# Two-layer diffusion trunk on eight cores: layer 0's first projections from scaled x, with the shift added later as columns

## The chip, the cores and the metric

One Trainium2 chip, all eight cores, one launch. The cores exchange nothing while they run: each holds 768 tokens and reads all the weights itself. The metric is the device time of the slowest core in microseconds.

## The reference, cut to what matters

Two layers; each is a mixer and an MLP, both behind an RMSNorm and a modulation by a condition vector. Only the entry of layer 0 is touched by the change:

```python
sh1, sc1, g1, sh2, sc2, g2 = silu(cond) @ w_mod + b_mod        # six vectors of 1024 per condition
h = rms_norm(x, norm1) * (1 + sc1) + sh1
q, k, v, g, u, z = split(h @ w_in)                             # 512, 512, 1024, 1024, 512, 512 columns
o, s_fin = bidir_retention(q, k * 128**-0.5, v, log_gamma, s0) # masks and decays exp(n * log_gamma)
ret_out = silu(g) * rms(o)
gm_out = gelu(u) * (spatial(norm(gelu(z))) + gmlp_b)
x = x + g1 * (concat(ret_out, gm_out) @ w_out)
h = rms_norm(x, norm2) * (1 + sc2) + sh2
x = x + g2 * (relu(h @ w1) ** 2 @ w2)
```

Layer 1 has a gated convolution in place of retention and gating. Each core holds tokens of up to two conditions: tokens 0 to 511 take condition 0 and tokens 512 to 767 take condition 1. Four cores hold one half of a long sequence each, and read its other half (the "foreign" x, 512 tokens) only to form keys and values and from them the retention state at the seam; the other four run the same program on zeros there.

## The kernel before, in words

The program is written engine by engine, with semaphores by hand; each engine runs its own list in order. Activations lie transposed, channels on partitions and tokens along the free axis: `xT` and `hT` are 8 chunks of 128 channels by 768 tokens. A projection is made in two column groups (512 and 256 tokens) over the 8 chunks, into PSUM banks; `claim` makes TensorE (PE) wait for the last reader of a bank.

**Weights.** GpSimd (POOL) loads all weights in an order written out in `weight_stream` (L85), in pieces of 1 MB in bf16, into a ring of eight slots (L337 to L363). Piece i is issued when piece i-3 has landed and, once the slots are used up, when its slot's old piece has been used (`free_order`). Slot 7 is lent to `hoN`, the foreign h. In the same list POOL raises six variances to the power -1/2 for the gating (L361), behind the first fifteen loads.

**The front.** Squares of x (L943) and a product with ones (L394) give the RMS; `xr` is x times it (L1332). Four pieces of `w_mod` are multiplied by the condition as 32 matmuls of two columns each (L404): scale and shift for channels 0 to 511, then for 512 to 1023. VectorE (DVE) adds the bias (L1276) and forms 1 + scale (L1313), and ScalarE (ACT) and DVE write `hT` = xr * Amod + shift (L978, L1341). Between the two halves ACT and DVE make the four decay masks in turn (L987, L1355, L1358), one head after the other through one buffer. ACT then makes the query decays (L992). PE multiplies q's weights with chunks 0 to 3 and, after the second half of hT, chunks 4 to 7 (L448 to L459); "warmers" (`keep_warm`, L434) are matmuls of ones whose result nobody reads.

**Behind it**, in PE's order (L498 to L670): keys k in four units, turned by transposes (L475) as they come, u in four units with the statistics of the foreign x between them (L483), keys and values of the foreign tokens, tile by tile (`ko`, `vo`, L517), each followed by products into the state (L542), then z in six groups (L645), v in twelve groups with scores, outputs and spatial gating between them, and g. SyncE (SP) loads the foreign x (L319), the state at the seam (L322) and `gbB` (L323).

Of the kernel before, what the change touches and what calls it, by code (L numbers as in the profile page):

```python
# [10 lines left out]
D = 1024  # L11
# [3 lines left out]
NSLOT = 8  # L15
INFLIGHT = 3
# [68 lines left out]
def weight_stream():  # L85

    s = [("mod", 0, 1, 0), ("mod", 0, 0, 0), ("in0", 0, IN0["q"]), ("mod", 0, 1, 1), ("mod", 0, 0, 1)]
    s += [("in0", 0, IN0[p]) for p in ("k", "u", "v0", "v1", "z", "g0")]
# [23 lines left out]
    free = [s[0], s[1], s[3], s[4]] + [("in0", 0, IN0[p]) for p in ("q", "u", "k")] + ["lent"]  # L112
    free += [("in0", 0, IN0[p]) for p in ("z", "v0", "v1")]
# [7 lines left out]
def _build(nc, counts):  # L121
# [41 lines left out]
    ring = [sb(f"ring{i}", [128, 4096], BF16) for i in range(NSLOT)]  # L163
    ident = sb("ident", [128, 128])
# [24 lines left out]
    pos["at"] = at_tq  # L189
    kso = sb("kso", [128, 2, 512], BF16)  # L190
    vo = sb("vo", [128, 2, 1024], BF16)
# [17 lines left out]
    qdT = sb("qdT", [128, 2, 4, 512], BF16)  # L209
    ksc = sb("ksc", [128, 6, 2, 512], BF16)  # L210
# [6 lines left out]
    pos["at"] = at_u + 6144  # L217
    kf = sb("kf", [128, 2, NT])

    pos["at"] = at_qk  # L220
# [8 lines left out]
    xo = sb("xo", [128, 2, 8, 256])  # L229
    triT = sb("triT", [128, 384])  # L230
# [5 lines left out]
    sqo = sb("sqo", [128, 8, 256], BF16)  # L236
# [8 lines left out]
    Sin_now = sb("Sin_now", [128, 8, 256], BF16)  # L245
    pos["at"] = at_S
# [36 lines left out]
    where = {"lent": NSLOT - 1}  # L283
    fill = {}
    for i, key in enumerate(stream):
        s = i if i < NSLOT - 1 else where[free_order[i - NSLOT + 1]]
        where[key] = s
        fill[key] = sum(1 for k in stream[:i] if where[k] == s) + 1
# [18 lines left out]
    def sp_program(sp):  # L307
# [12 lines left out]
        sp.wait_ge(*ve.at("mask", 3))  # L320
        sp.wait_ge(*ac.at("qdec"))
        sp.dma_start(out=SinF[:, :, :], in_=s0[:, :, :]).then_inc(*ld["s0"].up(0, by=16))  # L322
        sp.dma_start(out=gbB[:, :, :], in_=gb_d[:, :, :]).then_inc(*ld["gb"].up(0, by=16))  # L323
# [13 lines left out]
    def pool_program(pool):  # L337
        def load(i):
# [5 lines left out]
            if i >= NSLOT - 1:  # L344
                old = free_order[i - NSLOT + 1]
                pool.wait_ge(*(ve if old[0] == "mod" and old[1:3] in MOD_ROWS else mm).at("piece", old))
            kind, l, *rest = stream[i]
# [4 lines left out]
        for i in range(15):  # L352
            load(i)
            if i == 11:
                pool.dma_start(out=wsT[:, :, :], in_=gws[:, :, :]).then_inc(*ld["gws"].up(0, by=16))
# [10 lines left out]
    def pe_program(pe):  # L366
# [48 lines left out]
        def standing(p, key, m, b):  # L415

            w = piece(("in0", 0, IN0[p]))
            for gi in (1, 0):
                a, b_, c = GRPS[gi]
                claim(b + gi)  # L420
                group(PS[b + gi][:, 0:b_ - a], [(w[:, k, m % 4 * 128:(m % 4 + 1) * 128], hT[:, k, a:b_]) for k in range(8)]
# [15 lines left out]
        for half in range(2):  # L437
            keep_warm((5, 7)[half], (6, 10)[half])
            modulation(0, 1, half, 6)
            keep_warm((5, 7)[half], (4, 16)[half])  # L440
            modulation(0, 0, half, 7)
            keep_warm((5, 6)[half], (20, 5)[half])
# [5 lines left out]
            for k in range(4 * half, 4 * half + 4):  # L448
                pe.wait_ge(*ac.at("h", 0, k))
                pe.wait_ge(*ve.at("h", 0, k))  # L450
                for m in range(4):
                    wt = w[:, k, m * 128:(m + 1) * 128]
                    inst = pe.matmul(PS[4 + m // 2][:, m % 2 * 256:m % 2 * 256 + 256], wt, hT[:, k, 512:768], start=(k == 0 and m % 2 == 0),  # L453
# [3 lines left out]
                    inst = pe.matmul(PS[m][:, :], wt, hT[:, k, 0:512], start=(k == 0), stop=(k == 7))  # L457
                    if k == 7:
                        inst.then_inc(*mm.up("q", m, 0))  # L459
        mm.mark("piece", ("in0", 0, IN0["q"]))  # L460
        for m in range(4):
            readers[m] = [ac.at("qT", m)]
            readers[4 + m // 2] = [ac.at("qTB", m)]


# [1389 lines left out]
```

## Time and profile before

| | |
|---|---|
| time, median of three runs | 662.69 us (662.53 to 663.21) |
| the profiled execution | 665.61 us; its slowest core, core 7, spans 664.6 us |
| the other cores | 660.5 to 664.4 us, mean granted clock of TensorE 0.981 to 0.991 |
| busy share of core 7: PE, DVE, ACT, POOL | 94%, 56%, 47%, 7% |
| DMA | 93.04 MB written, mean 140 GB/s |

The profiled execution is core 7 of that one run; all times of the rows are microseconds from the start of its span. Durations of matmuls include the way through the array, so that of two matmuls in a row the second starts before the first one's end; for the pace of a group one takes the start of the next.

### The profile page before, as it was taken

The numbers are of one execution on the slowest core, as the hardware profiler recorded it, in microseconds if no ns is written. First come the engines' busy times: TensorE is split into PE (matmuls) and PEld (weight loads), VectorE is DVE, ScalarE is ACT, GpSimd is POOL, SyncE is SP. The second block draws the span as 40 slices with busy tenths as digits, with TensorE's granted clock in tenths as the row PEclk, the third lists the DMA queues.
The fourth block names the chain that finished last, engine by engine and source line by source line (L and its number), as shares of the span: only waits on it lengthen the run. The fifth ranks groups of instructions, "written<-read, shape, count | busy, mean of one in ns | idle before, by whom it ended". The sixth has DMA issues, their size and how long they took to land.

```text
span 664.6 us, 12270 instructions; the slowest of 8 cores (660.5 to 664.6 us)
## 1 busy us (share of the span) xinstructions
PE 625.1 (94%) x4207; PEld 373.3 (56%) x4207; DVE 369.2 (56%) x782; ACT 312.5 (47%) x563; POOL 45.3 (7%) x87
## 2 busy tenths in 40 slices
PE   0789999999899999999999999999999999999994
PEld 0245644567556655666566666666556566444583
DVE  0374543854735476666996115988857666312134
ACT  0746754466515497776121114333668777411011
POOL 1000011100101000000000000010000000000000
PEclk9999999999989999999999999999999999999998
DMA  8999999826999995693999999899955487640013
GB/s 233 155 169 205 226 178 153 148 103 117 179 166 171 172 167 111 101 167 69 159 170 170 172 172 172 152 167 173 166 109 98 95 126 136 107 77 1 0 63 129
DMA packets 18877, 93.04 MB, mean 140 GB/s; under 512 B 2432, under 2 KB 6912, under 8 KB 9216
## 3 DMA queue, kind: packets, MB, share of 16 engines
q0 software_dynamic: 11088, 78.78, 71.1%
q1 hardware_dynamic: 7728, 13.47, 6.3%
q8 instruction: 35, 0.57, 0.3%
q14 instruction: 26, 0.21, 0.1%
HBM read 164.73 MB, written 6.29 MB: 257 GB/s over the span
## 4 chain that ended last, share of the span: by engine, by line
PE 85%; DMA 7%; DVE 3%; issue 3%; ACT 1%; DVEq 0%; SPq 0%; POOL 0%; ACTq 0%; POOLq 0%
PE ps L725 53%; PE ps L377 16%; PE ps L907 13%; DMA ring<-l_w_mod 5%; DMA xT<-xin 2%; DVE bst L1426 1%; PE ps L457 1%; DVE xT L1669 0%; PE ps L395 0%; PE ps L575 0%; PE ps L475 0%; PE ps L453 0%; ACT sqo L1025 0%; PE ps L542 0%; PE ps L394 0%
## 5 line engine op out<-in xcount | busy, mean ns | idle before, releaser
L725 PE MATMUL ps<-hT,ring 128*128 128x512 bf16 (+1 forms) x1408 | 232.5, 327 | 0.5 <-DVE wbias L1600 0.3
L725 PEld LDWEIGHTS ps<-hT,ring 128*128 128x128 bf16 x1408 | 137.6, 98 | 91.1 <-issue 3.0
L1602 DVE TENSOR_TENSOR tq<-ps,rstd 128x256 f32<-128x256 f32 (+1 forms) x160 | 87.0, 555 | 61.3 <-ACT aT L1204 40.1
L1201 ACT ACTIVATE rl<-tq,wbias 128x256 f32<-128x256 f32 (+1 forms) x128 | 76.4, 606 | 28.0 <-DVE tq L1602 26.8
L725 PE MATMUL ps<-aT,ring 128*128 128x512 bf16 (+1 forms) x512 | 84.2, 326 | 0.0
L907 PE MATMUL ps<-aT,ring 128*128 128x512 bf16 (+1 forms) x512 | 83.9, 326 | 0.0
L1296 DVE SCALAR_TENSOR_TENSOR prod<-ring,scB 128x1024 bf16<-128x1024 bf16 x64 | 76.0, 1217 | 0.0
L1189 ACT ACTIVATE hT<-xT,Amod 128x256 bf16<-128x256 f32 (+1 forms) x48 | 26.8, 605 | 90.9 <-DVE xT L1566 90.9
L907 PEld LDWEIGHTS ps<-aT,ring 128*128 128x128 bf16 x512 | 50.1, 98 | 33.5
L725 PEld LDWEIGHTS ps<-aT,ring 128*128 128x128 bf16 x512 | 49.9, 98 | 32.3
L1566 DVE SCALAR_TENSOR_TENSOR xT<-ps,mod,xT 128x256 f32<-128x256 f32 (+1 forms) x48 | 28.6, 614 | 54.9 <-PE ps L725 53.4
L1204 ACT ACTIVATE aT<-rl 128x768 bf16<-128x768 f32 x64 | 54.0, 843 | 5.9
L377 PE MATMUL ps<-hT,ring 128*128 128x256 bf16 (+1 forms) x256 | 46.2, 337 | 0.5 <-DVE Amod L1313 0.5
L1678 DVE SCALAR_TENSOR_TENSOR xT<-ps,mod,xT 128x512 f32<-128x512 f32 (+1 forms) x16 | 9.9, 618 | 62.3 <-PE ps L907 60.2
L377 PEld LDWEIGHTS ps<-hT,ring 128*128 128x128 bf16 x256 | 25.5, 101 | 16.8 <-issue 4.1
L377 PE MATMUL ps<-ring,hT 128*128 128x512 bf16 x144 | 33.5, 379 | 0.0
L350 POOL DMA_DIRECT2D ring<-l_ffn_w x32 | 16.9, 528 | 233.4 <-PE ps L725 147.0
L1254 ACT ACTIVATE tq<-xT 128x512 f32<-128x512 f32 (+1 forms) x12 | 6.3, 522 | 51.2 <-DVE xT L1678 41.6
L394 PE MATMUL ps<-nsq,ones_bf 128*128 128x256 bf16 x22 | 6.8, 308 | 19.3 <-ACT nsq L943 19.3
L725 PE MATMUL ps<-mixT,ring 128*128 128x256 bf16 (+1 forms) x128 | 23.4, 326 | 0.0
L725 PE MATMUL ps<-mix1T,ring 128*128 128x256 bf16 (+1 forms) x128 | 22.3, 337 | 0.6 <-DVE mix1T L1637 0.6
L943 ACT ACTIVATE nsq<-xT 128x768 bf16<-128x768 f32 x20 | 16.3, 831 | 13.6 <-DVE xT L1566 12.7
(150 smaller groups left out, 630.1 us busy)
## 6 DMA issues: line engine op xcount, KB each, us to landing
ring<-l_ffn_w POOLq DMA_DIRECT2D x32, 1024.0 KB, 14.1
ring<-l_w_mod POOLq DMA_DIRECT2D x24, 1024.0 KB, 16.8
ring<-l_w_in POOLq DMA_DIRECT2D x14, 1024.0 KB, 18.6
xT<-xin SPq DMA_DIRECT2D x4, 768.0 KB, 10.2
ns<-Sfp SPq DMA_DIRECT2D x12, 256.0 KB, 2.4
ring<-l_w_out POOLq DMA_DIRECT2D x4, 768.0 KB, 13.0
xo<-xoth SPq DMA_DIRECT2D x2, 1024.0 KB, 19.7
ring<-l_w_out POOLq DMA_DIRECT2D x2, 1024.0 KB, 14.4
```

The lines of the kernel that those rows point to most:

```text
L350: pool.dma_start(out=ring[where[stream[i]]][:, 0:n], in_=src).then_inc(*slot[where[stream[i]]].up(i, by=16))
L377: inst = pe.matmul(out, l, r, start=(i == 0), stop=(i == n - 1))
L725: inst = pe.matmul(PS[b][:, 0:width], w[:, k, m * 128:(m + 1) * 128], rhs(k), start=(first and k == ks[0]), stop=(last and k == ks[-1]))
L907: inst = pe.matmul(PS[b][:, 0:b_ - a], w[:, k, :], aT[:, k, a:b_], start=(k == 0), stop=(k == 31))
L943: act.activation(nsq[:, k % 2, :], xT[:, k, :], AF.Square).then_inc(*ac.up("nsq", n, k))
L1189: act.activation(hT[:, mg, a:b_], xT[:, mg, a:b_], AF.Copy, scale=Amod[:, l * 2 + ni, mg, c:c + 1]).then_inc(*ac.up("h", n, mg, gi))
L1201: act.activation(rl[:, m % 2, a:b_], tq[m % 3][:, a:b_], AF.Relu, bias=wbias[2 * l][:, m, c:c + 1]).then_inc(*ac.up("relu", l, m, gi))
L1204: act.activation(aT[:, m, :], rl[:, m % 2, :], AF.Square).then_inc(*ac.up("a", l, m))
L1296: dve.scalar_tensor_tensor(prod[:, c, :], w[:, j, :], 1.0, scB[:, c, :], OP.mult, OP.mult, accum_out=macc[:, r, j, c:c + 1]).then_inc(*ve. ...
L1566: dve.scalar_tensor_tensor(xT[:, mg, a:b_], PS[pbank[key + (mg,)] + gi][:, 0:b_ - a], mod[l][:, which * 8 + mg, c:c + 1], xT[:, mg, a:b_], ...
L1602: dve.tensor_tensor(out[:, a:b_], PS[b][:, 0:b_ - a], rstd[:, a:b_], OP.mult).then_inc(*ve.up(*sig, gi))
L1678: dve.scalar_tensor_tensor(xT[:, mg, a:b_], PS[(8 * gi + mg) % 6][:, 0:b_ - a], mod[1][:, 40 + mg, c:c + 1], xT[:, mg, a:b_], OP.mult, OP. ...
```

## The change

The first projections q, k and u are made from `hx` = xr * Amod, without the shift. Their shift is the product of the weights with the shift vector, two columns per block (one per condition), made later (`bias_columns`) and added by ACT and DVE when q, k and u get their final form. So the stream brings the scale pieces, q, k and u first and the two shift pieces behind u. `hT`, with its shift, is made later, from x anew (`x_again`, into `xn`), for z, v and g. The foreign x is loaded by POOL behind the fifth piece, as its tile now lies over the masks' inputs. q, k and u lie unfinished in `q0`, `k0`, `uT`; `k0` and `hoN` take three ring slots, so the ring starts with five. The four foreign key tiles come ahead of the value tiles, which go by halves of the value columns, with k's transposes between them.

The diff, cut (`q_out`, `k_out` and `u_out` of ACT and DVE are now plain copies out of PSUM; moved definitions are left out):

```diff
-    s = [("mod", 0, 1, 0), ("mod", 0, 0, 0), ("in0", 0, IN0["q"]), ("mod", 0, 1, 1), ("mod", 0, 0, 1)]
-    s += [("in0", 0, IN0[p]) for p in ("k", "u", "v0", "v1", "z", "g0")]
+    s = [("mod", 0, 1, 0), ("in0", 0, IN0["q"]), ("mod", 0, 1, 1)] + [("in0", 0, IN0[p]) for p in ("k", "u")]
+    s += [("mod", 0, 0, 0), ("mod", 0, 0, 1)] + [("in0", 0, IN0[p]) for p in ("v0", "v1", "z", "g0")]
...
-    free = [s[0], s[1], s[3], s[4]] + [("in0", 0, IN0[p]) for p in ("q", "u", "k")] + ["lent"]
-    free += [("in0", 0, IN0[p]) for p in ("z", "v0", "v1")]
+    free = [s[0], s[2], s[5], s[6]] + [("in0", 0, IN0[p]) for p in ("q", "u")] + ["lent5", "lent6"]
+    free += [("in0", 0, IN0["k"]), "lent7"] + [("in0", 0, IN0[p]) for p in ("z", "v0", "v1")]
...
-        sp.wait_ge(*piece_ready(("mod", 0, 0, 1)))
-        for b in range(2):
-            sp.dma_start(out=xo[:, b, :, :], in_=xoth[b]).then_inc(*ld[f"xo{b}"].up(0, by=16))
...
+        sp.wait_ge(*piece_ready(("in0", 0, IN0["v1"])))
+        sp.wait_ge(*mm.at("u", 3, 0))
         sp.dma_start(out=SinF[:, :, :], in_=s0[:, :, :]).then_inc(*ld["s0"].up(0, by=16))
+        sp.wait_ge(*mm.at("So", 1, 3))
         sp.dma_start(out=gbB[:, :, :], in_=gb_d[:, :, :]).then_inc(*ld["gb"].up(0, by=16))
...
-        for i in range(15):
+        for i in range(5):
             load(i)
+        pool.wait_ge(*ve.at("mask", 3))
+        pool.wait_ge(*ac.at("qdec"))
+        for b in range(2):
+            pool.dma_start(out=xo[:, b, :, :], in_=xoth[b]).then_inc(*ld[f"xo{b}"].up(0, by=16))
+        for i in range(5, 15):
+            load(i)
...
         for half in range(2):
-            keep_warm((5, 7)[half], (6, 10)[half])
+            keep_warm((5, 7)[half], (6, 4)[half])
             modulation(0, 1, half, 6)
-            keep_warm((5, 7)[half], (4, 16)[half])
-            modulation(0, 0, half, 7)
-            keep_warm((5, 6)[half], (20, 5)[half])
+            keep_warm((5, 7)[half], (24, 7)[half])
...
+        for m in range(4):
+            k_unit(m)
         pe.wait_ge(*piece_ready(("in0", 0, IN0["u"])))
+        for m in range(4):
+            u_unit(m)
+        other_stats(0, 6)
+        other_stats(1, 7)
+        modulation(0, 0, 0, 4)
+        keep_warm(3, 20)
+        modulation(0, 0, 1, 5)
+        pe.wait_ge(*ve.at("sh", 0))
+        bias_columns("k", 6)
+        bias_columns("q", 7)
+        bias_columns("u", 4)
+        mm.mark("piece", ("in0", 0, IN0["q"]))
...
         for t in range(4):
+            other_k(t)
+        for hv in range(2):
+            for t in range(4):
+                other_v(hv, t)
+                if t > 0:
+                    other_states(hv, t - 1)
+                elif hv > 0:
+                    other_states(0, 3)
+                if t % 2 == 1:
+                    turned(2 * hv + t // 2)
+        mm.mark("piece", "lent5")
+        mm.mark("piece", "lent6")
```

New functions (`bias_columns` on PE; `x_again` and `hx_out` on DVE, the latter also on ACT; the others on ACT):

```diff
+        def bias_columns(p, b):
+            claim(b)
+            w = piece(("in0", 0, IN0[p]))
+            for m in range(4):
+                inst = group(PS[b][:, 2 * m:2 * m + 2], [(w[:, k, m * 128:(m + 1) * 128], hT[:, k, 768:770]) for k in range(8)])
+            inst.then_inc(*mm.up("bias", p))
...
+        def x_again(k):
+            if k >= 4:
+                dve.wait_ge(*ac.at("h", 0, k - 4))
+                dve.wait_ge(*ve.at("h", 0, k - 4))
+            dve.tensor_tensor(xn[:, k % 4, :], xT[:, k, :], rstd[:, :], OP.mult).then_inc(*ve.up("xn", k))
...
+        def k_final(m):
...
+            for a, b_, c in GRPS:
+                act.activation(k0[:, m, a:b_], k0[:, m, a:b_], AF.Identity, bias=wbias[0][:, 4 + m, c:c + 1]).then_inc(*ac.up("kb", m))
+        def q_final(m):
...
+            for a, b_, c in GRPS:
+                act.activation(qk[:, m, 0, a:b_], q0[:, m, a:b_], AF.Identity, bias=wbias[0][:, m, c:c + 1]).then_inc(*ac.up("qT", m))
```

The new order on ACT, behind the copies of q and k, and on DVE, behind the masks (which keep their place between `hx_out(0)` and `hx_out(1)` on both):

```diff
+        u_out(0)
+        u_out(1)
+        other_square()
+        u_out(2)
+        u_out(3)
+        other_rms(0)
+        other_rms(1)
+        other_h(0, (0, 1, 2, 3))
+        h_out(0)
+        other_h(0, (4, 5))
+        other_h(1, (4, 5))
+        k_final(0)
+        h_out(1)
+        k_final(1)
+        for m in range(4):
+            q_final(m)
+            vo_out(0, m)
+            if m == 1:
+                k_final(2)
+            if m == 3:
+                k_final(3)
+        k_turned(0)
+        k_turned(1)
+        vo_out(1, 0)
+        gelu_u(0)
...
+        hx_out(1)
...
+        u_out(2)
+        other_square()
+        u_out(3)
+        other_norm(0)
+        other_norm(1)
+        modulation(0, 0, 0, 4)
+        other_h(1, (0, 1, 2, 3))
+        h_out(0)
+        for k in range(4, 8):
+            x_again(k)
+        modulation(0, 0, 1, 5)
+        dve.wait_ge(*ve.at("mod", 0, 0, 1))
+        dve.tensor_copy(hT[:, :, 768:770], mod[0][:, 0:8, :]).then_inc(*ve.up("sh", 0))
+        other_h(0, (6, 7))
+        other_h(1, (6, 7))
+        bias_out("k", 4, 6)
+        bias_out("q", 0, 7)
+        bias_out("u", 8, 4)
+        other_k(0)
+        h_out(1)
+        other_k(1)
+        q_final(0)
...
+        k_final(0)
+        k_turned(0)
```

## Rows read from the trace of the kernel before

**Rows 1.** The page, busy time and share of the span of each engine

```profile
PE 625.1 (94%) x4207; PEld 373.3 (56%) x4207; DVE 369.2 (56%) x782; ACT 312.5 (47%) x563; POOL 45.3 (7%) x87
```

**Rows 2.** The chain of waits, first 200 us: start us, length us, what

```profile
31.78 19.25 DMA ring<-l_w_mod
```

**Rows 3.** The timeline of POOL: start, length, instruction [idle before it, releaser]

```profile
38.81 0.53 POOL L350 DMA_DIRECT2D ring<-l_w_in  x1 [6.50 <-DMA ring<-l_w_in]
...
51.62 0.53 POOL L350 DMA_DIRECT2D ring<-l_w_in  x1 [6.41 <-DMA ring<-l_w_mod]
```

**Rows 4.** The timeline of DVE, last mask and second scale columns

```profile
48.96 0.76 DVE L1358 TENSOR_TENSOR Mm<-dec 128x256 f32<-128x256 f32 x2
...
49.96 0.24 DVE L1313 SCALAR_TENSOR_TENSOR Amod<-mod,vecBT 128x4 f32<-128x4 f32 x2
```

**Rows 5.** The timeline of ACT, second half of hT and query decays

```profile
52.59 2.93 ACT L978 ACTIVATE hT<-xr,mod,Amod 128x512 bf16<-128x512 f32 x4 [4.80 <-DVE mod L1276]
55.43 3.28 ACT L992 ACTIVATE qdec<-qrow,lgB 128x256 f32<-128x256 f32 x8
```

**Rows 6.** The timeline of PE, warmers, columns, projections

```profile
32.30 4.48 PE L434 MATMUL ps<-ones_bf 128*128 128x512 bf16 x20
...
51.16 0.94 PE L377 MATMUL ps<-scT,ring 128*128 128x2 bf16 x32 [0.75 <-DMA ring<-l_w_mod]
...
53.66 0.27 PE L453 MATMUL ps<-hT,ring 128*128 128x256 bf16 x1 [0.46 <-DVE hT L1341]
...
73.91 0.82 PE L475 MATMUL ps<-ident,kf 128*128 128x128 f32 x6
...
82.13 1.03 PE L377 MATMUL ps<-sqo,ones_bf 128*128 128x256 bf16 x8 [0.49 <-ACT sqo L1025]
...
85.60 7.07 PE L377 MATMUL ps<-ring,ring 128*128 128x512 bf16 x32
...
107.63 1.89 PE L377 MATMUL ps<-ring,hT 128*128 128x512 bf16 x8
```

**Rows 7.** The timeline of DVE, normalizing x and the foreign x

```profile
34.84 3.56 DVE L1332 TENSOR_TENSOR xr<-xT,rstd 128x768 f32<-128x768 f32 x4
...
80.36 2.35 DVE L1386 TENSOR_TENSOR xo<-xo,rstd 128x1024 f32<-128x1024 f32 x2
...
87.78 1.38 DVE L1390 TENSOR_SCALAR ring<-xo,Amod,mod 128x256 bf16<-128x256 f32 x4
```

**Rows 8.** The timeline of ACT, the pieces that the change reuses

```profile
72.38 1.06 ACT L1017 ACTIVATE ksc<-ps,kd 128x384 bf16<-128x384 f32 x2
...
78.83 0.42 ACT L1034 ACTIVATE rstd<-rstd 128x256 f32<-128x256 f32 x1
...
82.36 2.08 ACT L1039 ACTIVATE ring<-xo,mod,Amod 128x256 bf16<-128x256 f32 x4
...
106.22 0.60 ACT L1076 ACTIVATE vo<-ps 128x512 bf16<-128x512 f32 x1 [1.88 <-PE ps L377]
```

**Rows 9.** Stretches: busy PE, PEld, DVE, ACT, POOL; clock, DMA, GB/s; core 0 last

```profile
36.00:38.00 2.00, 0.78 (x4) 0.17 (x2) 2.00 (x3) 1.62 (x3) 0.00 (x0) 1.00 1.00 168
...
184.00:186.00 2.00, 2.00 (x6) 0.71 (x5) 0.42 (x1) 0.19 (x1) 0.53 (x1) 0.50 1.05 196
...
186.00:188.00 2.00, 2.00 (x11) 1.27 (x10) 0.48 (x1) 0.60 (x1) 0.00 (x0) 0.65 0.99 169
...
66.00:70.00 4.00, 4.00 (x25) 2.62 (x23) 1.66 (x4) 1.82 (x5) 0.35 (x1) 0.81 1.04 233
```

**Rows 10.** DMA issues; landing of the pieces of L350; timeline of POOL

```profile
xo<-xoth SPq DMA_DIRECT2D x2, 1024.0 KB, 19.7
...
DMA to landing us min/median/max: 9.1/16.7/28.6
...
111.71 0.56 POOL L361 TENSOR_TENSOR bst<-bst,mhalf 128x1 f32<-128x1 f32 x1 [2.29 <-DVE bst L1430]
```

**Rows 11.** Waits of PE from 155 us on: total us, times, longest

```profile
PE ps L377 <- DVE mod L1276: 1.9, 2, 1.6
```

More of the change, by code:

```diff
@@ new lines, in other_states @@
+        def other_states(hv, t):
+            b = 4 + hv
+            if t == 0:
+                claim(b)
+            pe.wait_ge(*ve.at("kso", t))
+            pe.wait_ge(*ac.at("vo", hv, t))
+            for i in range(2):
+                h = 2 * hv + i
+                inst = pe.matmul(PS[b][:, i * 256:(i + 1) * 256], kso[:, t, h * 128:(h + 1) * 128], vo[:, t % 2, i * 256:(i + 1) * 256],
+                                 start=(t == 0 and i == 0), stop=(t == 3), skip_group_check=True)
+            inst.then_inc(*mm.up("So", hv, t))
+            readers[b] = [ve.at("Sin", 2 * hv + 1)]
@@ new lines, in act_program, with other_square, other_rms @@
+        for m in range(4):
+            act.wait_ge(*mm.at("k", m, 0))
+            act.activation(k0[:, m, 0:512], PS[kbank[m]][:, :], AF.Copy).then_inc(*ac.up("k0", m))
+        def other_square():
+            act.wait_ge(*ld["xo0"].at(0))
+            act.activation(hoN[:, 0, :, :], xo[:, 0, :, :], AF.Square).then_inc(*ac.up("sqo", 0))
+        def other_rms(b):
+            ro = orstd[:, b * 256:(b + 1) * 256]
+            act.wait_ge(*mm.at("osum", b))
+            act.activation(ro, PS[6 + b][:, 0:256], AF.Ln, scale=1.0 / D, bias=EPS).then_inc(*ac.up("oln", b))
+            act.wait_ge(*ac.at("oln", b))
+            act.activation(ro, ro, AF.Exp, scale=-0.5).then_inc(*ac.up("ors", b))
@@ new lines, in other_h, with h_out @@
+        def other_h(b, ks):
+            act.wait_ge(*ve.at("mod", 0, 0, ks[0] // 4))
+            act.wait_ge(*ve.at("xon", b, ks[0] // 4))
+            for k in ks:
+                act.activation(hoN[:, b, k, :], xo[:, b, k, :], AF.Identity, scale=Amod[:, 0, k, 0:1],
+                               bias=mod[0][:, k, 0:1]).then_inc(*ac.up("ho", b))
+        def h_out(half):
+            act.wait_ge(*ve.at("mod", 0, 0, half))
+            for k in range(4 * half, 4 * half + 4):
+                act.wait_ge(*ve.at("xn", k))
+                act.activation(hT[:, k, 0:512], xn[:, k % 4, 0:512], AF.Identity, scale=Amod[:, 0, k, 0:1],
+                               bias=mod[0][:, k, 0:1]).then_inc(*ac.up("h", 0, k))
@@ L1332, in x_rms, with hx_out @@
                 dve.tensor_tensor(xr[:, k, :], xT[:, k, :], rstd[:, :], OP.mult).then_inc(*ve.up("xr", k))
-        def h_out(half):
-            for i, which in enumerate((1, 0)):
-                modulation(0, which, half, 6 + i)
-            dve.wait_ge(*ve.at("mod", 0, 0, half))
+        def hx_out(half):
+            modulation(0, 1, half, 6)
             dve.wait_ge(*ve.at("Amod", 0, 0, half))
@@ L1346, in dve_program @@
         x_rms(range(4))
-        h_out(0)
+        hx_out(0)
         x_rms(range(4, 8))
@@ L1408, in dve_program @@
+        other_k(3)
+        q_final(2)
+        q_final(3)
+        k_final(0)
         k_turned(0)
-        k_out(2)
+        k_final(1)
         k_turned(1)
-        k_out(3)
-        u_out(0)
+        k_final(2)
+        k_final(3)
         k_turned(2)
-        u_out(1)
         k_turned(3)
-        u_out(2)
-        other_norm(0)
-        u_out(3)
-        other_norm(1)
-        for t in range(4):
-            other_k(t)
         def z_stats(t):
```

338 lines of the change are left out of this document (166 added, 172 removed).

## The prediction

> **What bounds the kernel now.** I read the page first: PE is busy 94% of the span [rows 1], so a change of order pays only where PE waits or works for nobody. The chain of waits says where that is. Its longest piece in the first 200 us is a load of modulation weights [rows 2]; behind it PE heads the chain nearly without a break. So the front is what this change is about, and the reader should lay the engines' timelines of the front side by side. POOL's shows the stream: piece i-3 lands when piece i is issued, so the third piece landed at 38.8 and the fifth, the second shift piece, at 51.6 [rows 3]. PE starts the second half of q at 53.66, as soon as the second half of hT comes [rows 6]. From there to the first z group at 107.63 PE runs almost gapless: 53.97 us [rows 6]. DVE's and ACT's timelines show a second thing that ends just before: the last decay mask is done at 49.72, and only then, by their order, do DVE and ACT turn to the second scale columns, which are ready at 50.20 [rows 4]. Two waits lie on top of each other in the front, the shift piece and the masks; the change removes the first alone.
>
> **Start of q's second half.** In the new order the second scale piece is the third, lands at 38.8 [rows 3], and PE has its columns by about 41. But `hx_out(1)` stands behind the masks on DVE and ACT as `h_out(1)` did. The masks run as before (their loop hands one buffer between ACT and DVE), less the one pair of shift additions in front of them, 0.2. So Amod is ready at 50.0 in place of 50.20; from ACT's start to PE's is 53.66 - 52.59 = 1.07 [rows 5, 6], so PE starts at about 51.1: **-2.6**. Of the warmers that stood between (10, 16 and 5) 4 and 7 are left; at 4.48 / 20 each [rows 6] they and the columns between them end 3.4 after the first half of q, at about 43, so PE waits some 8 us before it.
>
> **The matmuls of q, k, u, the transposes, statistics, foreign keys and values** are the same on both sides, in another order, so the 53.97 stands; I take off the wait of 0.5 for a square [rows 6] and add 0.2, as one more pair of state products comes before z: **-0.3**.
>
> **From the statistics to the foreign keys.** Before, foreign h was made beside u and k's transposes. Now it comes behind the statistics, and so does hT's columns for the shift, on which the next PE work waits (`sh`). PE's own work there is 2 x 0.94 for the two shift pieces and 4.5 for twenty warmers [rows 6], 6.4, before the wait. DVE's list from the end of the first statistics to `sh`, in order: ACT's Ln and Exp 0.9 (twice the 0.42 of Exp and a gap) [rows 8]; two foreign normalizations of 2.35, 4.7 [rows 7]; shift columns with their waits 0.5; four foreign h and four hT pieces at 1.38 each, 2.8 [rows 7]; `x_again(4)` to (7), 3.6 [rows 7], which can't start before ACT has finished its first hT chunk (ACT: four of 2.08 / 4 and one of 2.93 / 4 behind the same shift columns, 2.8 [rows 5, 8], just as late as DVE); shift columns again and the copy 0.6. Sum 13.1. The first statistics end about 0.9 before the second [rows 6], so PE, after the second, gets `sh` at 12.2; the 6.4 lie under it, the rest, 5.8, is waiting. Then three groups of bias columns, 3 x 0.94 = 2.8 [rows 6]. The foreign keys start 15.0 later than they would behind the statistics: **+15.0**. Nothing else in PE's list can fill this.
>
> **The clock.** PE has two new waits, 8 us and 5.8 us, each followed by dense work. In one place of the trace, where PE was left short of work by the gating, the clock stood at 0.50 and then 0.65 in the next two stretches of 2 us (1.2 GHz for most of it), and PE lost 0.5 x 2 + 0.35 x 2 = 1.7 [rows 9]. In another, with PE busy for 0.78 of 2 us, it stayed at 1.00 [rows 9]. So each wait costs 0 to 3.4 (none, or twice the observed); I take 1.7 each, as both new waits are longer than that second one: **+3.4**. The Trainium skill (TensorE: Matmul & The Clock Gate, section on HAM oscillation) speaks against the change here: a wait that leaves TensorE idle drops its clock to half, and the work behind the wait starts slow. By that rule both waits cost and the sum stands; were there no such effect the sum would be 3.4 smaller.
>
> **Finishing k and q on ACT.** Two additions (512 and 256 columns) per block cost 2.93 / 4 + 2.08 / 4 = 1.25 on ACT [rows 5, 8]. PE's second `turned` needs ACT's `k_turned(0)` to free its bank. From the end of the first value group, ACT has four evictions of 0.60, three `q_final`, two `k_final` and `k_turned` of 1.06 [rows 8] in front of it: 2.4 + 3.75 + 2.5 + 1.1 = 9.7. PE gets there after three groups of 7.07 / 4 = 1.77 [rows 6], three state pairs of about 0.2 and one `turned` of 0.7 (six transposes, 0.82 with the way through the array [rows 6]): 6.5. PE waits **+3.2** (with a block at the eviction's 0.60 and the Exp's 0.42 for the smaller part [rows 8], 1.02, it would be 2.0). DVE's `q_final` and `k_final` start with the first foreign keys and lie beside the value groups; what ACT waits for there comes earlier than ACT does.
>
> **Queues moved past.** POOL holds the foreign x until ACT's query decays are done; these come 2.6 earlier than before, at 58.71 - 2.6 = 56.1 [rows 5]. Both shift pieces stand behind it, and the DMA engines stand idle from 51 to 57. The two loads of 1 MB took 19.7 beside others [rows 10], so they land by 76, before the statistics' end at about 81 (51.1, plus the 31.9 that lie before the foreign keys [rows 6], less four `turned` and the 0.5, plus 1.7 of clock), and the shift pieces at two more spacings of about 6.4 [rows 3]: 89 at the worst, 78 if the foreign x takes its bytes' share alone. They are wanted at 81 and 87: 0, at most 2.4. Values and z are issued as slots come free at 82 to 97 and land at least ten before they are used. **But POOL also makes the power for z**, behind load 14. Load 11 waits for `lent5`, free at the last `turned`, which is when z starts (Z); load 14 waits until load 11 has landed, Z + 9.1 at the fastest, 16.7 in the median [rows 10]. The queue is empty then, so I take 10. The power takes 0.56 [rows 10], the shift, the scaling (0.73, as 512 columns of hT) and hand-overs 1.3: `spatial(0)` can start at Z + 11.9. PE wants it after five z groups, Z + 8.9: **+3.0** (2.1 to 9.7).
>
> **Sum**: -2.6 - 0.3 + 15.0 + 3.4 + 3.2 + 3.0 = +21.7. The z, v and g stages and both MLPs are unchanged and follow PE. Against the profiled execution's 665.6 that is 687.3; it lies 2.9 above the median, so as a median 662.7 + 21.7 = **684.4**. With the low ends (no clock loss, 2.0, 2.1) it is 678.9; with one of the two large high ends, the median landing, 691.1.
>
> **Rivals.** (1) *The scale piece, not the masks, releases the second half.* If ACT and DVE reach hx before the masks end, PE starts at about 41 and saves 10 more, and the first clock loss: 672 to 674. For it: the piece lands at 38.8 [rows 3]; against it: both engines' written order. (2) *The stream takes the delay back.* Not slower: if the weights paced PE behind 155 us, a late front would be waited out, as PE would find its pieces landed; it decides from the point where PE waits for pieces there at least 21 us, and would give 662 to 664. Against it: of the 8 rows of PE's waits from 155 on the largest is 1.9, and none names a DMA [rows 11]; the slots are also freed by PE, so the stream moves with it. (3) *More is lost*: the late landing for z and twice the clock loss, or the dense k and u units held at 0.81, as core 0 was for 4 us and more in this stretch [rows 9]: 692 to 698.
>
> **Chances.** Forecast (678.9 to 691.1) 0.79; rival 1 0.07; rival 3 0.09; rival 2 0.05, of which 0.03 within 0.2% and 0.02 faster. A difference under 0.2% can't be told from none here. Slower by over 0.2% is so 0.95. The range reaches from rival 1 to just past the forecast's upper end, 673.5 to 692, and leaves out the rest of rivals 2 and 3.
>
> **What would show it.** In the changed profile: PE's first matmul of q's chunk 4 at 51 (rival 1: 41); a wait of PE for DVE of about 6 us behind the twenty warmers, `sh` copied 13 us after the first statistics; the clock at half behind both waits; PE waiting about 3 us for ACT's `ksc` in the second `turned`; POOL's first power behind a DMA, and the first z group near 126 in place of 107.6. I am wrong if z starts before 118, or if PE's waits behind 200 us shrink by as much as the front has grown.

## The result and the profile after

| | before | after |
|---|---|---|
| time, median of four runs each | 662.61 us (661.44 to 663.21) | 689.66 us (689.10 to 690.43) |
| ratio, 95% interval | | 1.0411 (1.0399 to 1.0424) |
| the profiled execution | 665.61 us | 689.2 us, core 3 the slowest with a span of 688.2 us |
| mean granted clock of the cores | 0.981 to 0.991 | 0.973 to 0.977 |

The change costs 27.05 us, 5.3 more than the 21.7 that were forecast; the time lies inside the range. In all times below, an execution in which the cores of one die ran at a lower clock than the others is left out. What an experiment gained is taken from 689.66; the kernel before, run beside each of them, had medians of 662.6 to 663.2.

TensorE's waits of the changed kernel between 40 and 190 us (on what; us in total, times, longest):

```profile
PE ps L468 <- DVE hx L1397: 6.5, 1, 6.5
PE ps L394 <- DVE hT L1528: 6.4, 1, 6.4
PE ps L670 <- ACT zn L1151: 5.9, 1, 5.9
PE ps L497 <- ACT ksc L1088: 2.8, 1, 2.8
```

Before, no wait in this stretch was over 2 us. These four are all new, and each was a term of the sum: q's second half behind the masks, the foreign keys behind `sh` (hT L1528), `spatial` behind the powers (zn), the second `turned` behind ACT (ksc). Where they stand, in the timeline of PE of the changed kernel (answers to [rows 6]):

```profile
51.03 0.37 PE L468 MATMUL ps<-hx,ring 128*128 128x256 bf16 x1 [6.49 <-DVE hx L1397]
...
58.88 20.96 PE L394 MATMUL ps<-hx,ring 128*128 128x256 bf16 x128
79.68 1.91 PE L394 MATMUL ps<-ring,ones_bf 128*128 128x256 bf16 x16
81.43 0.94 PE L394 MATMUL ps<-scT,ring 128*128 128x2 bf16 x32
82.23 4.48 PE L451 MATMUL ps<-ones_bf 128*128 128x512 bf16 x20
86.55 0.94 PE L394 MATMUL ps<-scT,ring 128*128 128x2 bf16 x32
93.93 2.70 PE L394 MATMUL ps<-hT,ring 128*128 128x2 bf16 x96 [6.44 <-DVE hT L1528]
96.49 12.65 PE L394 MATMUL ps<-ring,ring 128*128 128x512 bf16 x48
108.98 0.38 PE L565 MATMUL ps<-vo,kso 128*128 128x256 bf16 x2
...
116.75 0.85 PE L497 MATMUL ps<-ident,k 128*128 128x128 f32 x6 [2.84 <-ACT ksc L1088]
...
128.28 1.89 PE L394 MATMUL ps<-ring,hT 128*128 128x512 bf16 x8
...
143.18 0.58 PE L670 MATMUL ps<-wsT,zn 128*128 128x128 bf16 x4 [5.89 <-ACT zn L1151]
```

One reads the price of a place from start to start. q's second half takes 58.88 - 51.03 = 7.85 where the same matmuls take 5.2 at the full clock (experiment 3). From the end of the statistics (81.43) to the foreign keys (96.49) it is 15.06. The first six foreign groups, counted to the first state product at 108.98, take 12.49 where six at the pace of [rows 6] take 10.4. The first z group starts at 128.28 in place of 107.63. Starts in two profiles can be compared only to about 1 us: q's second half, whose front is the same in the changed kernel and in experiments 2, 6 and 9, starts at 51.03, 50.45, 50.73 and 49.84. DVE's timeline shows what the 15.06 waits for: PE has made the second shift columns at 87.5, and DVE takes them only at 93.17.

```profile
93.17 0.22 DVE L1334 TENSOR_TENSOR mod<-ps,vecAT 128x4 f32<-128x4 f32 x2
```

Stretches of the changed kernel (columns as in [rows 9]: busy PE, PEld, DVE, ACT, POOL; clock; DMA; GB/s):

```profile
50.00:52.00 2.00, 0.97 (x4) 0.58 (x5) 1.14 (x4) 1.95 (x4) 0.00 (x0) 0.50 0.00 0
...
56.00:58.00 2.00, 2.00 (x12) 1.17 (x11) 1.19 (x1) 0.00 (x0) 1.64 (x3) 0.88 0.00 0
...
92.00:94.00 2.00, 0.07 (x3) 0.10 (x4) 1.90 (x6) 0.45 (x1) 0.00 (x0) 0.50 1.13 152
...
118.00:120.00 2.00, 2.00 (x7) 0.67 (x5) 1.78 (x4) 0.74 (x2) 0.00 (x0) 0.50 0.00 0
...
146.00:148.00 2.00, 2.00 (x9) 1.01 (x8) 1.70 (x5) 1.15 (x3) 0.63 (x2) 0.50 1.02 172
```

The clock is at 0.50 (1.2 GHz) behind all four waits, not behind two. The DMA engines carry nothing from 50 to 58: POOL, next, is held by the query decays until 56, as was forecast. Timeline of POOL in the changed kernel (answers to [rows 3, 10]):

```profile
56.36 1.47 POOL L368 DMA_DIRECT2D xo<-xoth  x2 [23.65 <-ACT qdec L1022]
...
129.04 1.08 POOL L361 DMA_DIRECT2D ring<-l_w_mod  x2 [30.27 <-PE ps L497]
...
140.74 0.53 POOL L361 DMA_DIRECT2D ring<-l_w_mod  x1 [10.07 <-DMA ring<-l_w_mod]
141.29 1.08 POOL L378 TENSOR_TENSOR bst<-bst,mhalf 128x1 f32<-128x1 f32 x2
...
183.44 0.53 POOL L361 DMA_DIRECT2D ring<-l_w_out  x1 [31.39 <-PE ps L394]
```

The last line is the load that takes v0's slot. In the kernel before it is

```profile
154.92 0.53 POOL L350 DMA_DIRECT2D ring<-l_w_out  x1 [31.05 <-PE ps L377]
```

Loads 11 to 13 go out just behind z's start, load 14 waits until load 11 has landed 11.7 later, and the powers stand behind load 14. From z's start to the release of v0's slot the changed kernel takes 55.16 (128.28 to 183.44), the kernel before 47.29. So 28.5 us are lost by 183 us. At the end of the two profiled executions it is 23.6; the one of before, 2.9 above its median, has behind that stage a fall of the clock, 1.7 [rows 9], and waits for `mod` of 1.9 [rows 11] that are 0.5 after: 3.1 of the 4.9.

### The profile page after: what moved, and what is told of

It reads as the page before. It is cut to its first block, busy times and chain, and to the rows that moved or that the text cites. A ratio compares the mean times of both kernels' runs of the same rounds, so it can differ in the third digit from the quotient of the medians.

```text
span 688.2 us, 12584 instructions; the slowest of 8 cores (684.1 to 688.2 us)
## 1 busy us (share of the span) xinstructions
PE 631.3 (92%) x4303; PEld 377.4 (55%) x4303; DVE 385.5 (56%) x810; ACT 323.1 (47%) x582; POOL 46.7 (7%) x89
## 4 chain that ended last, share of the span: by engine, by line
PE 82%; DVE 5%; ACT 4%; issue 4%; DMA 3%; SPq 0%; DVEq 0%; POOL 0%; ACTq 0%; POOLq 0%
PE ps L757 51%; PE ps L394 16%; PE ps L939 12%; DMA vecBT<-vecB 2%; DMA ring<-l_w_mod 2%; DVE xr L1390 1%; PE ps L472 1%; PE ps L412 1%; DVE xo L1484 1%; DVE dec L1423 1%; ACT dec L1017 0%; ACT nsq L975 0%; DVE xT L1798 0%; PE ps L411 0%; DVE Mm L1426 0%
## 5 line engine op out<-in xcount | busy, mean ns | idle before, releaser
L757 PEld LDWEIGHTS ps<-hT,ring 128*128 128x128 bf16 x1408 | 137.4, 98 | 90.5 <-issue 1.0
L1695 DVE SCALAR_TENSOR_TENSOR xT<-ps,mod,xT 128x256 f32<-128x256 f32 (+1 forms) x48 | 28.5, 614 | 53.9 <-PE ps L757 53.9
L394 PE MATMUL ps<-ring,hT 128*128 128x512 bf16 x144 | 35.9, 398 | 0.0
L394 PE MATMUL ps<-hT,ring 128*128 128x2 bf16 (+2 forms) x224 | 24.8, 257 | 6.9 <-DVE hT L1528 6.4
L394 PE MATMUL ps<-ring,ring 128*128 128x512 bf16 x96 | 25.5, 424 | 0.0
L394 PEld LDWEIGHTS ps<-ring,hT 128*128 128x128 bf16 x144 | 14.6, 102 | 15.2 <-issue 2.5
L394 PEld LDWEIGHTS ps<-hT,ring 128*128 128x128 bf16 x224 | 14.9, 100 | 14.6 <-issue 7.7
```

The source lines that it names most:

```text
L394: inst = pe.matmul(out, l, r, start=(i == 0), stop=(i == n - 1))
L757: inst = pe.matmul(PS[b][:, 0:width], w[:, k, m * 128:(m + 1) * 128], rhs(k), start=(first and k == ks[0]), stop=(last and k == ks[-1]))
L1695: dve.scalar_tensor_tensor(xT[:, mg, a:b_], PS[pbank[key + (mg,)] + gi][:, 0:b_ - a], mod[l][:, which * 8 + mg, c:c + 1], xT[:, mg, a:b_], ...
```

## The experiments

**1. The scale ahead of the later masks.** The changed kernel; on DVE and ACT:

```diff
-        for h in range(4): ... mask h ...
-        hx_out(1)
+        for h in range(4): ... mask h ...
+            if h == 1:
+                hx_out(1)
```

> The changed kernel with the second half of hx made after the second mask, not after the fourth, on ACT and DVE. Theory (the masks hold the second half of q): PE's first matmul of q's second half comes at about 45 in place of 51.0, with the clock at full there, so that the four chunks take 5.2 and not 7.9; the statistics of the foreign x end near 72.5 in place of 81.4. Next late is the second shift piece, which lands near 79, and the chain to the shift columns, 13 behind the first statistics. Time 680 to 683. Rival (something else than the masks is late, such as the piece or the load of x): start stays at 51, time 688 to 691.

687.14 us (685.77 to 687.79), ratio 1.0367 (1.0351 to 1.0383): 2.5 gained, less than expected. Timeline of PE, this kernel:

```profile
45.38 0.27 PE L468 MATMUL ps<-hx,ring 128*128 128x256 bf16 x1 [1.59 <-DVE hx L1398]
...
50.58 2.76 PE L394 MATMUL ps<-hx,ring 128*128 128x256 bf16 x16
57.04 20.04 PE L394 MATMUL ps<-hx,ring 128*128 128x256 bf16 x112 [3.70 <-DVE q L1436]
```

The masks did hold the start: it comes 5.65 earlier and runs at the full clock, 5.2. But two masks and the product on qdec, which waits for ACT's decays, now stand ahead of q's eviction on DVE, and the second k unit, which needs that bank, waits 3.7. The statistics end at 78.67 in place of 81.43. The masks cost twice, and this edit takes only one of the two away. The new wait also brings the clock down (0.50 from 58 to 60): from the start of q's second half to the end of the statistics it is 33.29, in place of 30.40.

**2. The powers ahead of load 11.** POOL, changed kernel:

```diff
-        for i in range(5, 15): load(i)
-        six powers
-        for i in range(15, NP): load(i)
+        for i in range(5, 11): load(i)
+        six powers
+        for i in range(11, NP): load(i)
```

> The changed kernel with POOL's six powers ahead of loads 11 to 14, so that no power stands behind a piece in flight. Theory (POOL's order makes the wait for zn): the first spatial product no longer waits 5.9, and the half clock behind that wait is gone; from the first z group to the release of v0's slot 47 in place of 55. Time 681 to 683. Rival (z is late for another reason, DVE's list or gbB): the wait moves by less than 2, time 687 to 690. If the gate's pieces, loaded later, become late, the gain shrinks: waits of PE for DMA would appear behind 180.

701.95 us (700.90 to 702.26), ratio 1.0590 (1.0575 to 1.0606): 12.3 slower. The wait on zn is gone, the z stage runs as before, and yet. Waits of ACT from 100 to 210 us, this kernel:

```profile
ACT Sfp L1172 <- DMA ns<-Sfp: 21.5, 2, 11.7
```

Loads 11 to 13 now go out at 143, with the stores of the final states. A store takes 12.9 us to land in the median of the twelve (2.4 before, 3.8 after), its buffer is not free when ACT needs it, and through ACT and DVE TensorE waits 9.6 and 7.0. My theory of one late power was too small; what is late next is the store.

**3. Both waits filled with warmers.** PE, changed kernel: 36 in place of 7 warmers ahead of q's second half, and

```diff
         modulation(0, 0, 1, 5)
+        keep_warm(3, 29)
         pe.wait_ge(*ve.at("sh", 0))
```

> The changed kernel with 36 warmers in place of 7 before q's second half and 29 more before the wait for the shift columns: both waits are filled, nothing else is moved. Theory (each wait costs its half clock): q's second half takes 5.2 in place of 7.9, the first six foreign groups 10.4 in place of 12.5, so 4.5 to 5 less, time 684.5 to 685.5. Rival (the clock falls for another reason, such as all cores at work together): no gain, 689 to 691.

686.12 us (685.56 to 686.56), ratio 1.0352 (1.0334 to 1.0369): 3.5 gained, less than the 4.5 to 5 expected. q's second half takes 5.2, so the slow clock there was worth 2.65. In front of the foreign keys PE is now busy without a gap, and the clock falls all the same. Stretches of this kernel:

```profile
90.00:92.00 2.00, 1.84 (x30) 1.01 (x29) 1.90 (x7) 0.97 (x2) 0.00 (x0) 1.00 1.12 147
92.00:94.00 2.00, 2.00 (x80) 1.97 (x77) 0.80 (x4) 2.00 (x5) 0.00 (x0) 0.84 0.91 127
94.00:96.00 2.00, 2.00 (x7) 0.65 (x5) 0.17 (x1) 2.00 (x4) 1.43 (x3) 0.50 0.83 147
```

What stands ahead of the fall is the three groups of bias columns, 96 matmuls of two columns in 2.5 us; that they cause it was not tested by a kernel without them. Six foreign groups take 11.8, so 1.4 of their 2.1 stay when the wait is filled.

**4. The kernel before, with its last mask moved behind `h_out(1)`.** The edit is that of 1, at `h == 2`, in the kernel before.

> The kernel before, with the second half of hT made after the third mask and the fourth mask behind it. Theory (before, the shift piece and the masks ended together, so neither alone is worth anything): q's second half still starts at 53.5 to 53.8 because the piece lands at 51; the fourth mask and the query decays come 3 later and are hidden by keys; 662 to 664. Rival (the masks alone held the front before): start near 50.5, time 659.5 to 660.5.

662.74 us (661.96 to 663.62), ratio 1.0000 (0.9991 to 1.0010). Timeline of PE, this kernel:

```profile
50.53 0.94 PE L377 MATMUL ps<-scT,ring 128*128 128x2 bf16 x32 [0.42 <-DMA ring<-l_w_mod]
...
53.03 0.27 PE L453 MATMUL ps<-hT,ring 128*128 128x256 bf16 x1 [0.46 <-DVE hT L1342]
```

Amod is ready at 47.5 here, in place of 50.2 [rows 4], and nothing starts earlier for it: q's second half starts 2.50 behind the second shift columns, as before (51.16 and 53.66). So before, the masks were free; the change made them the limit.

**5. The shift first on DVE.** Changed kernel; the twenty warmers between the shift pieces are also out, and ACT's `h_out(0)` stands behind `other_h(0, (4, 5))`:

```diff
         other_norm(0)
-        other_norm(1)
         modulation(0, 0, 0, 4)
-        other_h(1, (0, 1, 2, 3)); h_out(0); x_again(4 to 7)
         modulation(0, 0, 1, 5)
         ... copy of sh ...
         other_h(0, (6, 7))
-        other_h(1, (6, 7)); bias_out(k, q, u)
+        other_norm(1); other_h(1, (0, 1, 2, 3)); other_h(1, (6, 7))
+        bias_out(k, q, u); h_out(0); x_again(4 to 7)
```

> The changed kernel with the shift columns and their copy ahead of the other slot's first h evictions on VectorE, and without the 20 matmuls between the two shift pieces. Theory (the shift arrives late for the foreign keys because it stands behind other_h on VectorE): the second shift columns stay at about 86.5 us where the DMA sets them, the copy of sh is done at about 88 instead of 93.5, the foreign keys start at about 90 instead of 96.5, the first z group starts at 120 to 122 instead of 128.3, and the time is 681 to 684 us. Rival (the foreign h evictions, now later, or ScalarE hold the bias columns and the foreign keys anyway): less than 2 us, 687.5 to 690.

680.22 us (679.76 to 681.42), ratio 1.0260 (1.0236 to 1.0284): 9.4 gained, somewhat more than expected. Timeline of PE, this kernel:

```profile
79.84 1.74 PE L394 MATMUL ps<-scT,ring 128*128 128x2 bf16 x64
83.39 2.65 PE L394 MATMUL ps<-hT,ring 128*128 128x2 bf16 x96 [1.81 <-DVE hT L1522]
86.29 12.88 PE L394 MATMUL ps<-ring,ring 128*128 128x512 bf16 x48 [0.25 <-DVE xo L1483]
```

The foreign keys start 10.2 earlier. The second shift piece, which I had thought to land near 86, is there by 81: the twenty warmers had hidden that. From the end of the statistics to the foreign keys it is 6.45 (79.84 to 86.29) in place of 15.06; the other 1.6 of the 10.2 lie ahead of the statistics. So 8.6 of the 15.06 was not work that the foreign keys need but the place of `sh` in DVE's list. The warmers went out in the same edit, and their share was not measured by itself.

**6. The powers ahead of load 14 alone.** As 2, with 14 in place of 11: loads 11 to 13 go out as in the changed kernel.

> The changed kernel with GpSimd's six powers between load 13 and load 14 instead of behind load 14. Theory (the powers wait behind load 14's wait for the transfer of load 11): the wait of the first spatial matmuls on zn (5.9 us) and the clock fall behind it are gone, the state stores do not collide since loads 11 to 13 start at 129 as before, and the time falls by 5 to 8 us, to 681.5 to 684.5. Rival (what is gained there is lost to stores that meet the load as when all powers stood ahead of load 11): no gain or a loss, 689 or more.

690.26 us (689.48 to 690.90), ratio 1.0406 (1.0386 to 1.0426): nothing gained; the theory missed. Waits of PE, and the one of DVE behind them, in this kernel:

```profile
PE ps L670 <- DVE gmT L1573: 3.8, 1, 3.8
...
PE ps L670 <- ACT v_tok L1164: 2.1, 1, 2.1
```

```profile
DVE ps L1571 <- DMA gbB<-gb: 6.0, 1, 6.0
```

The first spatial matmuls start at 136.65, 6.5 earlier than after, and `gmT` then waits for the constant gb. The change had put its transfer behind the last foreign state on SP, at 130 (59 before), beside loads 11 to 13; it lands 14.8 later. After, the late power had covered that.

**7. The masks aside.** As 1, with q's evictions ahead of the last mask on DVE, the query decays on ACT behind q's copies, and the product on qdec behind `x_again(1)`.

> The changed kernel with q's second half released after the scale, the second pair's hx_out behind mask 1, q's evictions ahead of the later masks, and the qdec product away from VectorE's path. Theory (the masks cost twice, once ahead of q's second half and once ahead of q's eviction): q's second half starts at about 45 instead of 51, the wait of 3.7 us on q's eviction does not appear, the statistics end at about 73 to 75 instead of 81.4; the second shift piece, which lands near 79 to 86, is then late next, so the time falls by 6 to 9, to 680.5 to 683.5. Rival (the eviction wait returns in another place, or the shift's landing takes the lead whole): 686 to 688, no more than with the scale moved alone.

681.35 us (680.71 to 681.66), ratio 1.0271 (1.0253 to 1.0289): 8.3 gained, as the theory said. q's second half starts at 45.30, the wait on q's eviction is gone, and the statistics end at about 73 in place of 81.4.

**8. Experiments 5 and 7 together.**

> The changed kernel with the two edits that helped most put together: the shift ahead of other_h on VectorE (alone 9.4 us), and q's second half released after the scale with the masks aside (alone 8.3 us). Theory (the two delays lie one behind the other but share a next limit, the landing of the second shift piece, which the first edit met at 86.5 us and the second left untouched near 80): the statistics end at 73 us, the second shift columns wait for their piece until about 80 to 82, the bias columns start at about 83, and the time is 676 to 679, less than the sum of the two gains. Rival (the gains add whole): 671 to 673.

678.22 us (678.03 to 678.37), ratio 1.0227 (1.0202 to 1.0252): 11.4, not 17.7. Timeline of PE, this kernel:

```profile
74.86 0.94 PE L394 MATMUL ps<-scT,ring 128*128 128x2 bf16 x32 [1.75 <-DMA ring<-l_w_mod]
81.47 0.99 PE L394 MATMUL ps<-scT,ring 128*128 128x2 bf16 x32 [5.68 <-DMA ring<-l_w_mod]
```

The shift pieces stand behind the foreign x on POOL, and with both delays of the engines gone their landing is the limit. The foreign keys start at 85.90 (86.29 in experiment 5), and v0's slot is free at 172.86 (172.76 in 5): where the further 2.0 of the time lie is not shown.

**9. The powers ahead of load 14, and gb early.** As 6, and

```diff
-    pos["at"] = at_nsq
+    pos["at"] = at_nsq + 4096
     gbB = sb("gbB", [128, 4, 128])
...
-        sp.wait_ge(*mm.at("So", 1, 3))
+        sp.wait_ge(*ve.at("xn", 7))
         sp.dma_start(out=gbB ...
```

> The changed kernel with GpSimd's powers ahead of load 14, as tried alone without gain, and the transfer of gb issued behind x_again(7) instead of behind the last foreign state (it lies in memory that is free by then). Theory (the powers alone gained nothing because gb, landing 14.8 us after its issue beside loads 11 to 13, was late next for the first product on VectorE and cost 3.8 and 2.1 us of TensorE): both waits of the spatial matmuls and the clock fall behind them are gone and the time is 681 to 684.5. Rival (the stores of the states, now earlier beside the loads, take it back): 687 or more.

690.17 and 690.27 us, two executions, without an interval on record; nothing gained. The rival holds: both spatial waits are gone, and in their place stand, in this kernel's waits of PE and of ACT,

```profile
PE ps L605 <- DVE PT L1615: 7.1, 1, 7.1
```

```profile
ACT Sfp L1172 <- DMA ns<-Sfp: 9.2, 1, 9.2
```

This is the wait of experiment 2, with loads 13 to 15 on the queues beside the stores.

**10. All of it, and the shift brought forward.** On 8 and 9: POOL issues loads 5 and 6 ahead of the masks' wait and the foreign x; PE makes the shift columns behind the first u unit and the statistics ahead of the last; DVE and ACT make `sh`, `h_out(0)` and `x_again(4)` to (7) between u's evictions; `k_final(2)` and (3) stand behind `k_turned(0)`.

> All edits that the runs point to, in one kernel: both of those that helped most, gb early with the powers ahead of load 14, and the shift brought forward: GpSimd issues the two shift pieces ahead of the masks and the foreign x, TensorE makes their columns behind the first u unit, the shift and h are made in VectorE's and ScalarE's idle time between the u units, and two of ScalarE's k_final are moved behind the first transposed keys. Theory (what holds the foreign keys is the shift alone): the foreign keys start at 78 to 81 us instead of 96.5, the first z group at 104 to 108 instead of 128.3, no wait over 2 us stands between q's second half and the last v group, and the time is 655 to 664, at or below the kernel before. Rival (the foreign x, which now lands behind the shift pieces, or the stream of weights behind it, holds the statistics and v): 668 to 675.

671.08 us (670.46 to 672.99), ratio 1.0124 (1.0089 to 1.0160). The front does what the theory said (foreign keys at 78.78, first z group at 108.07), the time does not: it is in the rival's range, though what holds PE most is a store, and not the foreign x or a late piece of weights. Waits of PE, this kernel; then its DMA queues from 134 to 142 us (packets, MB, share), and its stores in all (KB each, median us to landing):

```profile
PE ps L606 <- DVE PT L1621: 6.5, 1, 6.5
PE ps L497 <- ACT ksc L1089: 2.6, 2, 1.8
```

```profile
q0 software_dynamic: 172, 1.28, 91.5%
q1 hardware_dynamic: 172, 0.18, 7.8%
```

```profile
ns<-Sfp SPq DMA_DIRECT2D x12, 256.0 KB, 8.2
```

The store again: issued at 129.53, it lets go of its buffer at 145.72. In the 8 us shown, the weights' queue (q0) and the stores' queue (q1) move 172 packets each, the weights in packets of 7.4 KB (1.28 MB / 172), the stores in packets of 1.0 KB. A store has some 256 of them. At the pace of those 8 us they take 11.9 us, by estimate; most of the other 4.3 lie ahead of them, as no packet of q1 shows before 133. By the Trainium skill (DMA: Bandwidth & Descriptors, section Queues, rings and completion order) an engine takes turns between its queues packet by packet; the trace agrees, with one store packet for each weight packet. The median store of the kernel before took 2.4; its loads 11 and 12 went out 15 to 21 us earlier (87.75 and 93.70 against 108.84 and on).

**11. Experiment 10, with the last gate pieces behind the stores.** `q_final(0)` to (3) stand ahead of the first foreign v on ACT, and on POOL:

```diff
+        pool.wait_ge(*ac.at("S_final", 9))
         for i in range(14, NP): load(i)
```

> The kernel with all edits, of 671.35 us, with two more: GpSimd holds loads 14 and 15 (the last gate pieces, used 50 us later) until the tenth state is evicted, and ScalarE's q_final all stand ahead of the first foreign v. Theory (in that kernel a state store landed 16 us after its issue because loads 13 to 15 were on the queues with it, which held ScalarE 8.7 us and TensorE 6.5 us): the wait on the store is gone, v0's slot is released at 153 to 157 us instead of 165.35, the waits in the transposes fall from 2.6 to under 0.5, and the time is 658 to 663. Rival (the bandwidth is needed in all: held loads make the gate or the output weights late): v0's slot is released as early, but the time stays at 666 or more.

657.77 us (657.23 to 659.89), ratio to the kernel before 0.9932 (0.9918 to 0.9945): faster than the kernel before by 0.7% and than the changed one by 31.9 us. The two largest waits of PE from 40 to 190 us, this kernel:

```profile
PE ps L759 <- DVE gtmp L1657: 1.6, 1, 1.6
PE ps L395 <- ACT uT L1064: 1.2, 1, 1.2
```

The store's wait and that of the transposes are gone; a store lands in 2.5 us in the median. The held loads made nothing late that PE's waits show. v0's release can't be read here, as load 16 stands behind the hold. The start of the first g group, which follows it closely, shows the same stretch: from the first z group it is 47.88 in the kernel before (107.63 to 155.51), 55.75 after, 57.89 in experiment 10 and 47.66 here (106.83 to 154.49).

**12. Experiment 9 with the same hold.** The diff is that of 11, on kernel 9.

> The changed kernel with the powers ahead of load 14 and gb early, which alone gained nothing, and with loads 14 and 15 held until the tenth state is evicted. Theory (the 5.9 us wait on the powers, the wait on gb and the wait on the state stores stand one behind the other, and each was seen only when the one before it was gone): with all three away no wait over 1 us is left between the first z group and the release of v0's slot, that stretch is 47 to 48 us as in the kernel before instead of 55.2, and the time is 681 to 684. Rival (something of that length stands behind these too): 687 or more.

682.25 and 683.04 us, ratio 1.0303 (1.0285 to 1.0322): 7.0 gained where 9 and 6 gained nothing. Waits of PE from 40 to 300 us, this kernel:

```profile
PE ps L469 <- DVE hx L1398: 7.9, 1, 7.9
PE ps L395 <- DVE hT L1529: 6.5, 1, 6.5
PE ps L498 <- ACT ksc L1089: 2.8, 1, 2.8
PE ps L758 <- DVE gtmp L1648: 1.6, 1, 1.6
```

The three front waits stand much as after (the last line is of the output stage); in the z and v stages nothing over 1 us is left, and from the first z group to the first g group it is 47.65, as before (57.26 in 9, 56.70 in 6). Power, gb and store stood one behind the other: one taken away gains nothing, nor do two, and all three gain the 7. The hold without the other two edits was not run.

## Why the prediction was right, and where it was not

| step of the prediction | forecast | in the profile after | tested by |
|---|---|---|---|
| start of q's second half | -2.6 | 53.66 to 51.03: -2.6 | 1, 4, 7 |
| statistics to foreign keys | +15.0 | 81.43 to 96.49: +15.1 | 5, 8, 10 |
| clock behind these two waits | +3.4 | 2.65 + 2.1 = +4.75 | 3 |
| the same matmuls, q to the first z group (what the other terms leave) | -0.3 | 53.97 to 52.90: -1.1 | not by itself |
| second `turned` | +3.2 | +2.84 | 10, 11 |
| clock behind that wait | not priced | 117.43 to 120.79 and on: +1.7 | not by itself |
| powers behind load 14, to v0's slot | +3.0 | 47.29 to 55.16: +7.9 | 2, 6, 9, 12 |

**What bounds it, start of q.** Two waits lay on each other in the front, and taking the shift piece away left the masks: experiment 4 shows that before they cost nothing, experiment 1 that after they held the start. What I had not seen is that they also hold q's eviction. It did not change the sum, as that wait shows only when the start is free. Rival 1 (start at 41) is out: 51.03. That -2.6 came out to the tenth is luck in part, as starts differ by about 1 between profiles. The wait was 6.5 and not some 8, as the warmers ended at 44.5 and not at 43.

**The 15.0** came out at 15.1, step by step: statistics' end at 81.43 (about 81), `sh` copied at 93.50, a wait of 6.4 (5.8). Experiment 5 shows what it was: 8.6 of it went with the order of DVE's list and the twenty warmers, and no work that a result needs went with it. "Nothing else in PE's list can fill this" holds for the order as written only: in experiment 10 u units stand there, and the foreign keys wait 0.75.

**The clock** was mis-sized. I took 1.7 for each of two waits; it was 2.65 and 2.1, and it fell behind the other two waits as well, which the sum had not priced. By the rule of the Trainium skill that the prediction weighed (TensorE: Matmul & The Clock Gate, section on HAM oscillation), a wait that idles TensorE leaves the work behind it slow; the trace after agrees in all four places, while in experiments 1, 5 and 7 the wait of 2.8 in the second `turned` had no fall behind it. Experiment 3 adds that 1.4 of the second loss stay without the wait; that they are the bias columns' own is argued from their place and not shown.

**Finishing k and q** was 2.84 for 3.2. In experiment 11, with ACT's `q_final` moved to where ACT had idled, it is gone.

**Queues moved past.** That the foreign x and the shift pieces would be there in time was right (no DMA among the waits). **The powers** are the step that failed: "Z + 9.1 at the fastest, 16.7 in the median ... I take 10. ... +3.0". Load 11 went out 0.76 behind Z and landed in 11.7, and load 14's own issue stood ahead of the power, so `spatial(0)` came at Z + 14.9, not 11.9: a wait of 5.9, and behind it the clock, 3.41 for a z group that takes 1.73. The bounds that I gave (2.1 to 9.7) are for the wait alone, and 5.9 lies inside them, but I took a value near the low end; with the clock behind it the term is 7.9, and that is 4.9 of the 6.8 by which the sum (21.7) fell short of the 28.5 at v0's release. I also counted the DMA here for one reader alone. That loads 11 to 13 go out beside gb, and loads 11 and 12 only 29 us ahead of the first store (42 and 36 before), was nowhere in the sum. In the changed kernel it costs nothing that the waits show, as the late power covers gb; it is what holds next once the power is moved (2, 6, 9).

The terms of the table add up to 28.6, as they must for the 28.5 at v0's release, since the fourth of them is a remainder: it carries whatever the others have wrong. The end, 27.05 by the medians, is near to it. So rival 2 (the stream takes the delay back) is out, and what rival 3 named, the late landing and more clock, came in part, without the slow k and u units: these took 20.8 at the full clock.

What the terms are worth is shown by taking them away: 7.0 for the powers, gb and stores (12), 11.4 for masks and `sh` (8), and with the shift pieces ahead of the foreign x and ACT's order (10, 11) 31.9 in all, past the kernel before. By the starts of the first z group (117.82 in 8, 106.83 in 11) some 11 of the last 13.5 lie ahead of z; how they divide between the shift pieces' place on POOL, the transposes and the clock was not taken apart. Nor was the 4.9 by which kernel 11 beats the kernel before: at its first g group it is only 1.0 ahead (154.49 against 155.51), and the rest comes later.

## What to carry to other kernels

A wait that is removed uncovers the one that lay under it, so list for each stall what is ready second and third; here one edit gained nothing (6), two gained nothing (9), and three gained 7 (12). A move in order moves loads too: ask which small transfers (a constant, a store) now share the queues with weights, because it is those that come late. And before an order is given up for its cost, look whether the lost time is work or only a place in a list: here 31.9 us came back with no work left out but twenty warmers.

## What the runs showed that I had not expected

- Matmuls of two columns are marked as busy time, and yet the clock fell as 96 of them ran or right behind them, with no wait over 0.2 us (experiment 3, 1.00 to 0.84 to 0.50; also in 5, 10 and 11, where 0.25 to 1.8 us of waiting lay beside them). In the kernel before, 32 between warmers left it at 1.00.
- The wait of 2.8 us in the second `turned` was followed by 0.50 in the changed kernel, and by no fall in experiment 5 (nor in 1 and 7). The stretch in experiment 5 in which the wait ends; the next one is at 1.00 too:

```profile
106.00:108.00 2.00, 1.23 (x9) 1.00 (x10) 0.27 (x1) 0.70 (x2) 0.00 (x0) 1.00 1.03 209
```

- A store of 256 KB took 2.4 us to land in the median of the kernel before; beside weight loads of 1 MB the first three took 12.6 to 16.1 (experiment 10) and 19.1 to 29.4 (experiment 2). A late store costs only where its buffer, one of three, is wanted again: in the kernel before the last three took 15.8 to 29.9, and ACT's waits name none of them.
